# Softmax denominators of the cached context: GpSimd sums the four probability tiles of two heads, and one product with ones per head takes their place

### Which function is being tuned?

```python
# neighbourhood attention of layer 1, latent tokens (2 x 2048 tokens, grid 32 x 64, 16 heads of 64)
s_loc = jnp.einsum('brqhd,brikhd->bhrqik', qg, kb) * scale + bias[None]   # 8 x 16 window, masked
s_ctx = jnp.einsum('brqhd,bnhd->bhrqn', qg, ck) * scale                   # 512 cached context keys
p = jax.nn.softmax(jnp.concatenate([s_loc, s_ctx], axis=-1), axis=-1)
p_loc = p[..., :kr * GRID_W].reshape(b, h, rows, GRID_W, kr, GRID_W).astype(v.dtype)
p_ctx = p[..., kr * GRID_W:].astype(v.dtype)
out = (jnp.einsum('bhrqik,brikhd->brqhd', p_loc, vb)
       + jnp.einsum('bhrqn,bnhd->brqhd', p_ctx, cv))
# then: x = x + gate * rmsnorm(out @ w_out), and the SwiGLU feed-forward
#   (silu(h @ w_gate) * (h @ w_up)) @ w_down, for prompt (32 x 256 tokens) and latent tokens
```

### What was edited?

For each pair of heads GpSimd adds the probability tiles of context blocks 0 and 1, then those of 2 and 3, then the two sums, in bf16, into three buffers `pt_sum`. TensorE multiplies the final sum with ones, once per head, after the local blocks; the four products with ones per head are gone, and the first local one opens the denominators. The local and corner denominators stay. In GpSimd's program the first add stands at step 3 and the other two at step 5 of a pair; for the first pair they stand at steps 0 and 1. ScalarE, before it overwrites a buffer that held a context tile, also waits for the add that reads it.

```diff
--- before.py
+++ after.py
@@ -80,7 +80,7 @@
 
 
 SIGS = ("mm", "sq", "acc", "hT", "qT", "kT", "sg", "sgd", "kTs", "hp", "bsum", "msb", "lnv", "rstd", "evA", "evD", "prod", "tn", "xup", "bias", "dvec",
-        "ca", "cap", "f0", "bbf", "fdc", "dcfix", "pT", "lnr", "rec", "oO", "stg", "xn", "xsq", "xln", "xrs", "xab", "xuv", "xu", "xsc",
+        "ca", "cap", "f0", "bbf", "fdc", "dcfix", "pT", "lnr", "rec", "ptsum", "oO", "stg", "xn", "xsq", "xln", "xrs", "xab", "xuv", "xu", "xsc",
         "cst", "sct", "l_c", "l_g", "l_b", "l_s", "l_f", "l_xo", "l_xh", "l_dx", "l_bmc", "out")
 
 
@@ -141,6 +141,7 @@
         LNV, RSTD, EVA, EVD, PROD, TN, XUP = (sig[n] for n in ("lnv", "rstd", "evA", "evD", "prod", "tn", "xup"))
         BIAS, DVEC, CAS, BBF, FDC, DCF = (sig[n] for n in ("bias", "dvec", "ca", "bbf", "fdc", "dcfix"))
         PT, LNR, REC, OO, STG = (sig[n] for n in ("pT", "lnr", "rec", "oO", "stg"))
+        PTSUM = sig["ptsum"]
         XN, XSQ, XLN, XRS, XAB, XUV, XU, XSC = (sig[n] for n in ("xn", "xsq", "xln", "xrs", "xab", "xuv", "xu", "xsc"))
         HP, ACC, CAP, F0 = sig["hp"], sig["acc"], sig["cap"], sig["f0"]
         CST, SCT, SGD, KTS, BSUM = sig["cst"], sig["sct"], sig["sgd"], sig["kTs"], sig["bsum"]
@@ -236,6 +237,7 @@
         pt_s = ring("pt_s", [sb("pT_s%d" % i, O_A + 8192 + 2048 * i, (2, 512)) for i in range(4)] +
                     [sb("pT_s%d" % (4 + i), O_B + 8192 + 2048 * i, (2, 512)) for i in range(2)])
         pt_c = sb("pT_c", O_B + 15360, (2, 8, 32))
+        pt_sum = [sb("pt_sum%d" % i, O_TN + 2048 * i, (2, 512)) for i in range(3)]
         rec_s = ring("rec_s", [sb("rec_s%d" % i, O_RS + 2048 * i, (512,), F32) for i in range(2)])
 
         COND = {"p": 0, "s": 1}
@@ -880,14 +882,10 @@
                     if u < 4:
                         for h in range(2):
                             po = h * 64
-                            pe.matmul(o[po:po + 64], lhsT=cv.tile(hp)[:, u, po:po + 64], rhs=pT[:, h], start=u == 0, stop=False,
-                                      skip_group_check=True)
-                        for h in range(2):
-                            po = h * 64
-                            m = pe.matmul(d[po:po + 64], lhsT=ones[:, 0:64], rhs=pT[:, h], start=u == 0, stop=False,
-                                          skip_group_check=True)
+                            m = pe.matmul(o[po:po + 64], lhsT=cv.tile(hp)[:, u, po:po + 64], rhs=pT[:, h], start=u == 0,
+                                          stop=False, skip_group_check=True)
                     else:
-                        for kt, ko, c0, q0, q1 in local_parts(u):
+                        for i, (kt, ko, c0, q0, q1) in enumerate(local_parts(u)):
                             tc = kt * 4 + ko // 128
                             n = 128 if q0 < 0 else q1 - q0
                             for h in range(2):
@@ -898,9 +896,14 @@
                             for h in range(2):
                                 po = h * 64
                                 dd = halo_cols(d[po:po + 64]) if q0 < 0 else d[po:po + 64, q0:q1]
-                                m = pe.matmul(dd, lhsT=ones[:, 0:64], rhs=pT[:, h, c0:c0 + n], start=False, stop=False,
+                                m = pe.matmul(dd, lhsT=ones[:, 0:64], rhs=pT[:, h, c0:c0 + n], start=u + i == 4, stop=False,
                                               skip_group_check=True)
                     if u == 6:
+                        pe.wait_ge(*PTSUM.of((hp, 2)))
+                        for h in range(2):
+                            po = h * 64
+                            pe.matmul(d[po:po + 64], lhsT=ones[:, 0:64], rhs=pt_sum[hp % 2][:, h], start=False, stop=False,
+                                      skip_group_check=True)
                         for h in range(2):
                             po = h * 64
                             pe.wait_ge(*PT.of(("cor", h)))
@@ -1357,6 +1360,10 @@
                         ev = pt_s.before(x)
                         if ev:
                             act.wait_ge(*ev)
+                        if u == 6:
+                            act.wait_ge(*PTSUM.of((hp, 0)))
+                        if u == 1 and hp > 0:
+                            act.wait_ge(*PTSUM.of((hp - 1, 1)))
                         act.wait_ge(*MM.of(("sc",) + x))
                         for h in range(2):
                             if u >= 4:
@@ -2086,6 +2093,19 @@
                     for u in range(7):
                         if u == 1 and 0 < hp < 7:
                             pair(hp + 1)
+                        if u == (3 if hp else 0):
+                            if hp > 1:
+                                pool.wait_ge(*MM.of(("pv", "s", hp - 2, 6)))
+                            pool.wait_ge(*PT.of(("s", hp, 1, 1)))
+                            pool.tensor_tensor(out=pt_sum[hp % 2], in0=pt_s.tile(("s", hp, 0)), in1=pt_s.tile(("s", hp, 1)),
+                                               op=ALU.add).then_inc(*PTSUM.up((hp, 0)))
+                        if u == (5 if hp else 1):
+                            pool.wait_ge(*PT.of(("s", hp, 3, 1)))
+                            pool.tensor_tensor(out=pt_sum[2], in0=pt_s.tile(("s", hp, 2)), in1=pt_s.tile(("s", hp, 3)),
+                                               op=ALU.add).then_inc(*PTSUM.up((hp, 1)))
+                            pool.wait_ge(*PTSUM.of((hp, 1)))
+                            pool.tensor_tensor(out=pt_sum[hp % 2], in0=pt_sum[hp % 2], in1=pt_sum[2],
+                                               op=ALU.add).then_inc(*PTSUM.up((hp, 2)))
                         yield
                 for _ in range(3):
                     yield
```

### What does the profiler show before the change?

How to read it: one execution, slowest core, us unless ns; L and a number is a source line. 1 busy time by engine, 2 the same in 40 slices (tenths; PEclk the granted TensorE clock), 3 DMA queues, 4 the chain that set the end, 5 groups by cost and what they waited for, 6 DMA issues and landing times.

```text
span 1273.5 us, 22465 instructions; the slowest of 8 cores (1259.5 to 1273.5 us)
## 1 busy us (share of the span) xinstructions
PE 1195.7 (94%) x7537; PEld 620.4 (49%) x7537; DVE 580.8 (46%) x995; ACT 582.8 (46%) x1086; POOL 153.6 (12%) x272
## 2 busy tenths in 40 slices
PE   1898998999999999999989999999999999999996
PEld 1653443445544555555545554554333444444465
DVE  1536354454254574211564343845655633418214
ACT  2456562523544554222577645764454315433122
POOL 5000034110001011101000000112111000101100
PEclk9897998999999999999999999999999999999998
DMA  9998548877466497845636643567565344858992
GB/s 202 173 169 168 129 86 166 165 157 183 81 115 115 83 155 135 137 87 86 149 84 126 143 86 66 102 117 124 92 112 89 51 81 86 138 110 126 166 250 72
DMA packets 50205, 158.00 MB, mean 124 GB/s; under 512 B 6032, under 2 KB 14384, under 8 KB 49840
## 3 DMA queue, kind: packets, MB, share of 16 engines
q0 software_dynamic: 35760, 127.97, 58.5%
q1 hardware_dynamic: 14336, 28.58, 6.7%
HBM read 265.62 MB, written 14.68 MB: 220 GB/s over the span
## 4 chain that ended last, share of the span: by engine, by line
PE 82%; DMA 7%; issue 4%; DVE 3%; ACT 3%; POOL 0%; DVEq 0%; ACTq 0%; POOLq 0%
PE ps L498 35%; PE ps L537 15%; PE ps L744 6%; PE ps L583 5%; PE ps L559 3%; PE ps L761 3%; PE ps L605 2%; DMA wd<-dW 2%; DMA wx<-guW 2%; DMA wm<-adaW 2%; PE ps L697 2%; DMA w<-guW 1%; PE ps L439 1%; PE ps L676 1%; PE ps L466 1%
## 5 line engine op out<-in xcount | busy, mean ns | idle before, releaser
L498 PE MATMUL ps<-hT_p,w 128*128 128x512 bf16 x1344 | 311.0, 385 | 10.0 <-DMA w<-guW 4.6
L498 PEld LDWEIGHTS ps<-hT_p,w 128*128 128x128 bf16 x1344 | 127.1, 99 | 172.5 <-issue 34.4
L498 PE MATMUL ps<-hT_s,w 128*128 128x512 bf16 (+1 forms) x880 | 162.8, 342 | 0.6 <-DMA w<-guW 0.6
L537 PE MATMUL ps<-act_p,wd 128*128 128x512 bf16 x704 | 155.3, 379 | 1.4 <-DMA wd<-dW 1.4
L1131 ACT ACTIVATE sg<-ps 128x512 f32<-128x512 f32 (+1 forms) x110 | 60.9, 558 | 196.5 <-PE ps L498 195.7
L1106 ACT ACTIVATE sq<-ps 128x512 bf16<-128x512 f32 (+1 forms) x107 | 58.3, 545 | 166.1 <-PE ps L537 106.1
L498 PEld LDWEIGHTS ps<-hT_s,w 128*128 128x128 bf16 x880 | 85.2, 98 | 70.5 <-issue 1.4
L1585 DVE TENSOR_TENSOR acc<-acc,sq 128x512 f32<-128x512 f32 (+1 forms) x64 | 40.2, 629 | 158.5 <-ACT sq L1106 158.5
L537 PEld LDWEIGHTS ps<-act_p,wd 128*128 128x128 bf16 x704 | 68.3, 98 | 83.0 <-issue 2.6
L1364 ACT ACTIVATE pT_s<-ps 128x512 bf16<-128x512 f32 x112 | 63.3, 597 | 55.2 <-DVE ps L1889 34.2
L1558 DVE TENSOR_TENSOR act_s<-sg,ps 128x512 bf16<-128x512 f32 (+1 forms) x66 | 40.0, 608 | 101.0 <-PE ps L498 93.8
(11 more groups left out here) (186 smaller groups left out, 1682.3 us busy)
## 6 DMA issues: line engine op xcount, KB each, us to landing
w<-guW POOLq DMA_DIRECT2D x75, 512.0 KB, 7.3
wd<-dW POOLq DMA_DIRECT2D x26, 704.0 KB, 8.3
w<-adaW POOLq DMA_DIRECT2D x28, 512.0 KB, 6.8
wm<-adaW POOLq DMA_DIRECT2D x20, 512.0 KB, 39.0
stage<-xtok_s SPq DMA_DIRECT2D x16, 512.0 KB, 11.2
w<-qkW POOLq DMA_DIRECT2D x16, 512.0 KB, 5.7
bm<-BM POOLq DMA_DIRECT2D x16, 384.0 KB, 7.6
wx<-guW POOLq DMA_DIRECT2D x11, 512.0 KB, 13.8
```

Of the source, the lines that this page charges most:

```text
L498: m = pe.matmul(b[:, 0:w], lhsT=wt[:, half, dc], rhs=hT_t[g, blk][:, dc], start=dc == 0, stop=dc == 7)
L537: m = pe.matmul(b[:, 0:w], lhsT=wt[:, fc], rhs=act_t[stg_][:, fc, cols(g, blk)], start=fc == 0, stop=fc == NFC - 1)
```

### How fast was the old version?

| what | value |
|---|---|
| time, median of 3 | 1275.23 us |
| profiled execution, its own time | 1275.13 us |
| its span, slowest core (core 6) | 1273.5 us |
| spans of the eight cores | 1259.5 to 1273.5 us |
| TensorE busy | 1195.7 us (94%) |
| VectorE, ScalarE busy | 580.8 us (46%), 582.8 us (46%) |
| GpSimd busy | 153.6 us (12%) |
| TensorE's share of the chain that ended last | 82% |

### What was expected?

TensorE was taken to bound the stretch, busy 159.25 of 165.00 us. Removed columns give 5.3 us, less 0.6 us for growing waits, with the adds costing nothing: 1270.6 us, range 1268.6 to 1274.2.

### Did it help?

Run time stayed within half a per cent, down by 0.35%.

The change took the time from 1275.69 us to 1271.29 us (medians of 19 runs each); the ratio is 0.9965, with a 95% interval from 0.9954 to 0.9975, which is 0.35%, or 4.5 us, faster.

What follows compares the result with a forecast made beforehand.

Steps and rivals of the forecast that it cites:

- The price of a product: Products with ones in the latent attention: each pair begins 0.21 to 0.22 us after the one before, not 0.38 us.
- The columns: TensorE, latent attention: four product pairs fewer and one more save 0.66 us per head pair, 5.3 us over eight.
- The reserve of 0.6 us: Step between the first two local scores: 0.6 us taken off the gain for growing TensorE waits for ScalarE.
- The adds: GpSimd, three adds of 1024 elements per head pair: 2.4 us each, upper estimate 4.3 us; both fit about 20 us.
- The tight place: First head pair: adds of 2.4 us end at 869.7, TensorE wants the sum at about 870, so no cost.
- The other side: Adds of 4.3 us or more stall TensorE 5 us in the first pair and delay exponentials in others: 1276 us.

### Why was the prediction right?

The prediction was 1270.6 us, a gain of 4.6 us, with 72% for faster; measured were 1271.29 us, a gain of 4.5 us by the ratio. The cause is TensorE's columns: the latent attention is threaded through a feed-forward that keeps TensorE busy nearly all of the time, and taking 64 products with ones out and putting 16 in makes that stretch 4.46 us shorter (151.40 to 146.94 us from the first to the last score product, the same on all eight cores). With the fewer products alone and no adds the stretch was 146.62 us; with the adds alone and the products of before it was 151.80 us. The gain is the products' 4.78 us, less 0.32 us that the adds cost.

- **The price of a product.** It was taken from the distance between starts, 0.216 us for the two heads together, and not from the 0.38 us that one product lasts. This holds: the step of the attention that lost one pair of products is 0.21 us shorter (3.15 to 2.94 us), the one that gained one 0.22 us longer (3.31 to 3.53 us). A price of 0.38 us for each single product would have forecast 18 us. The Trainium skill, TensorE: Matmul & The Clock Gate, Part 3, says that products at different tile positions run at the same time in the array; the trace agrees, as two products of 512 columns, one per head, take 0.216 us together.
- **The columns.** 5.3 us was forecast for them; with the products alone they gave 4.78 us. Part of the difference is rounding (24 pairs of products at 0.216 are 5.2 us); the rest is in the step with three pairs fewer, which became 0.60 us shorter on average and not 0.65. From the shortest such step before to the shortest after it is 3.57 - 2.93 = 0.64 us, so the price holds there too; the other steps after the change are up to 0.14 us longer than the shortest, but for the fifth pair of heads, where TensorE waits 1.1 us for VectorE before the change and after it. What delays the rest is open.
- **The reserve of 0.6 us.** It was taken off for longer waits for ScalarE at the score banks, since TensorE would come 0.65 us sooner to banks whose last exponential was estimated to end only 0.3 us ahead of it. No row showed that estimate, and it was wrong: before the change the exponentials ended 0.74 to 1.92 us ahead, and the trace shows no wait for them in that step, though after the change they end only 0.14 to 1.38 us ahead. The waits grew by 0.3 us only, from 4.6 to 4.9 us, and not because TensorE got there sooner: without the adds they stayed at 4.6 us. They grew at one pair, where ScalarE paused 0.28 us between two exponentials. That the total is right to 0.1 us is luck: the columns gave 0.5 us less than forecast and the adds took 0.3 us, and a reserve made for another reason nearly covered both.
- **The adds.** 2.4 us each was the likely case and 4.3 us the upper one; they take 2.12 us. The Trainium skill, GPSIMD Engine Reference, section 3.1, gives about 2.6 cycles of 1.2 GHz per element for a two-input add, measured in fp32. An estimate from that page is 1024 x 2.6 / 1200 = 2.2 us, and the 2.12 us measured here in bf16 agree.
- **The tight place.** The first pair of heads was named as the only tight one, with its sum ready 0.3 us before TensorE wants it (at 869.7 and about 870 us). It was ready at 869.35 and taken at 870.93, on a core that enters the attention 0.9 us later (850.06 for 849.16 us): 1.6 us in hand, since the adds are shorter than forecast and begin about 0.5 us sooner after the first score product. That the place is tight is shown: with the first pair's adds at the same steps as in the other pairs, behind one more weight load, the sum came 2.21 us late and the kernel was no faster than before (1273.75 us, ratio 0.9997, 0.9982 to 1.0012).
- **The other side.** Adds of over 4.3 us were priced at 1276 us. With every add made twice, 4.4 us for 2.12, the kernel took 1279.66 us (ratio 1.0036). The direction was right and the size too small: TensorE waited 4.17 us for the first sum, but against the whole change it lost 9.2 us, since it also waited 1.18 us for ScalarE, then ran its next products at a lower clock (a granted clock of 0.50, 3.59 us for eight in place of 1.90), and lost 1.0 us in the second pair, 0.80 us of it in a wait for that pair's sum.

### What carries over to other kernels?

Price a product by the distance between starts, with what runs beside it in the array, and not by its duration. Work that an idle engine takes over costs little as long as its result is ready before it is wanted; look for the one place where it is not, which here was the first round, and check what stands ahead of it in that engine's own program: one weight load between the adds cost 4.0 of 4.5 us. Count a stall of TensorE at more than its length, as its clock may fall after it: a wait of 2.21 us cost 2.4 us on the core where the clock stayed and 4.0 us on the seven where it fell.

### What did the runs show of the hardware?

- With the first pair's adds at the steps of the other pairs, TensorE had one wait of 2.21 us in a stretch that had run at a granted clock of 1.00. After it the clock fell on seven of eight cores (0.86, 0.50 and 0.78 in the next three stretches of 2 us on core 4) and stayed at 1.00 on the eighth, core 7, with the same program and the same wait. Eight products of 512 columns took 2.72 and 2.46 us on core 4 and 1.90 us on core 7. The Trainium skill, TensorE: Matmul & The Clock Gate, HAM oscillation, tells of waits for a DMA after which the products start at the lower clock. The trace with every add made twice agrees: on core 4, after a wait of 4.17 us, the next 2 us had a granted clock of 0.50. The wait of 2.21 us shows that a shorter one can lower the clock too, on core 4 only after the products had begun, and that the same wait need not do it every time.
- 24 adds of 128 x 1024 elements in bf16 on GpSimd, with VectorE busy for about 60% of the stretch beside them, took 2.11 to 2.17 us each, and slowed VectorE's adds of a tile in PSUM and one in SBUF by nothing (692 ns with and without them).
- ScalarE paused for 0.28 us between two exponentials of the sixth pair, for no reason that the trace shows, on every core of the four kernels with the adds and on none of the two without them.
